# Four slots for the up weights, low parts written over the loaded weights, one low part made on GpSimd

### Which function is being tuned?

```python
def expert_block(args):
    tok, gate, e = args
    h = xf[tok]
    y = (jax.nn.silu(h @ w1[e]) * (h @ w3[e])) @ w2[e]
    return y.astype(F32) * gate[:, None]
...
x = layer_norm(DN_ALPHA * x + mix, ln1_g[l], ln1_b[l])
ffn = moe_ffn(x, router_w[l], router_bias[l], exp_w1[l], exp_w3[l], exp_w2[l], sh_w1[l], sh_w3[l], sh_w2[l])
x = layer_norm(DN_ALPHA * x + ffn, ln2_g[l], ln2_b[l])
```

### What was edited?

There are four slots for the up weights, two of them (`EARLY_UP`) loaded ahead in the stage before, and again at the stage's end. The low parts are written over the loaded weights, by a second view of the same memory as float32r, so a slot is free only when the matmuls of its expert are done. The low part of the third weight is subtracted on GpSimd. The four operations that mark an expert's tokens become one.

```diff
-    for j in range(2):
-        sp.dma_start(sb["w13"][:, 0, j], ...).then_inc(landed, 16)
-AHEAD = 3 * 16
+    for e in range(EARLY_UP):
+        for j in range(2):
+            sp.dma_start(sb["w13"][:, e, j], ...).then_inc(landed, 16)
+EARLY_UP = 2
+AHEAD = (1 + 2 * EARLY_UP) * 16
...
+def _two_views(nc, ctx, name, shape):
+    at = -(-nc.sbuf_base // 32) * 32
+    loaded = ctx.enter_context(nc.sbuf_tensor(name, shape, F32))
+    return loaded, nc.alloc_sbuf_tensor_at(name + "_lo", shape, F32R, offset=at)
...
                 def load(x):
-                    b = x.slot % 2
-                    if x.has(-2):
-                        sp.wait_ge(S["up_lo_b"], x.n - 1)
-                    if x.has(-1):
-                        sp.dma_start(w13[:, b, 0], w1[e]...).then_inc(S[f"up{b}_in"], 16)
-                        sp.dma_start(w13[:, b, 1], w3[e]...).then_inc(S[f"up{b}_in"], 16)
                     if x.has(-SLOTS):
-                        sp.wait_ge(S["dn_lo"], x.n - SLOTS + 1)
+                        sp.wait_ge(S["up_made"], x.n - SLOTS + 1)
+                    if x.has(-EARLY_UP):
+                        sp.dma_start(w13[x.slot][:, 0], w1[e]...).then_inc(S[f"up{x.slot}_in"], 16)
+                        sp.dma_start(w13[x.slot][:, 1], w3[e]...).then_inc(S[f"up{x.slot}_in"], 16)
+                    if x.has(-SLOTS):
+                        sp.wait_ge(S["down_made"], x.n - SLOTS + 1)
                     if x.has(-1):
                         sp.dma_start(w2[x.slot], w2d[e]...).then_inc(S[f"dn{x.slot}_in"], 16)
                 _laps(sp, load)
                 sp.wait_ge(S["rows_turned"], NE)
-                sp.wait_ge(S["up_lo_b"], NE - 1)
-                sp.wait_ge(S["dn_lo"], NE - SLOTS + 1)
+                sp.wait_ge(S["up_made"], NE - SLOTS + EARLY_UP)
+                sp.wait_ge(S["down_made"], NE - SLOTS + 1)
                 _load_ahead(sp, d, sb, l, S["ahead_in"])
...
+                def dn_lo(x):
+                    pool.wait_ge(S["dn_hi"], x.n + 1)
+                    pool.tensor_tensor(w2_lo[x.slot], w2[x.slot], w2_hi[:, x.slot % 2].bitcast(F32), ALU.subtract
+                                       ).then_inc(S["dn_lo"], 1)
...
                     if x.has(3):
                         gather(x + 3)
+                    dn_lo(x)
...
-                    for t in range(NT):
-                        o = dve.tensor_scalar(hot[:, b, t, :], number, posm[:, t, bass.ds(x.n, 1)], None, ALU.is_equal)
+                    dve.tensor_tensor(hot[:, b], number.unsqueeze(1).to_broadcast([P, NT, CAP]),
+                                      posm[:, :, bass.ds(x.n, 1)].to_broadcast([P, NT, CAP]), ALU.is_equal)
...
-                    dve.tensor_tensor(w13_lo[:, :, k, :], w13[:, x.slot % 2, :, k, :], w13_hi[:, :, k, :].bitcast(F32),
+                    dve.tensor_tensor(w13_lo[x.slot][:, :, k, :], w13[x.slot][:, :, k, :], w13_hi[:, :, k, :].bitcast(F32),
                                       ALU.subtract)
-                def dn_lo(x):
-                    dve.wait_ge(S["dn_hi"], x.n + 1)
-                    if x.has(-2):
-                        dve.wait_ge(S["down_made"], x.n - 1)
-                    dve.tensor_tensor(w2_lo[:, x.slot % 2], w2[x.slot], w2_hi[:, x.slot % 2].bitcast(F32), ALU.subtract)
```

More of the change, by code:

```diff
@@ L1098, in _load_ahead @@
     sp.dma_start(sb["w2_first"][:], down[bass.ds(l * NE, 1)].rearrange("o p j c -> p (o j) c")).then_inc(landed, 16)
-    for j in range(2):
-        sp.dma_start(sb["w13"][:, 0, j], up[j][bass.ds(l * NE, 1)].rearrange("o p k f -> p (o k) f")).then_inc(landed, 16)
-AHEAD = 3 * 16
+    for e in range(EARLY_UP):
+        for j in range(2):
+            sp.dma_start(sb["w13"][:, e, j], up[j][bass.ds(l * NE + e, 1)].rearrange("o p k f -> p (o k) f")).then_inc(landed, 16)
+EARLY_UP = 2
+AHEAD = (1 + 2 * EARLY_UP) * 16
 def _experts(nc, d, sb, l):
     with ExitStack() as ctx:
-        S = _named(ctx, nc, "up0_in up1_in dn0_in dn1_in dn2_in dn3_in hot_ready picked_made index_ready "
+        S = _named(ctx, nc, "up0_in up1_in up2_in up3_in dn0_in dn1_in dn2_in dn3_in hot_ready picked_made index_ready "
                             "rows0_in rows1_in rows2_in rows3_in rows_turned rows_hi_a rows_hi_b rows_lo up_hi_a up_lo_a up_hi_b up_lo_b dn_hi dn_lo "
@@ L1114, in _experts @@
         T = lambda name, shape, dt=F32: ctx.enter_context(nc.sbuf_tensor(name, shape, dt))
-        w13 = sb["w13"]
-        w2_other = T("w2", [P, SLOTS - 1, 2, D])
-        w2 = [sb["w2_first"][:]] + [w2_other[:, i] for i in range(SLOTS - 1)]
+        w13_other, w13_other_lo = _two_views(nc, ctx, "w13_other", [P, SLOTS - EARLY_UP, 2, KD, FF])
+        w2_other, w2_other_lo = _two_views(nc, ctx, "w2", [P, SLOTS - 1, 2, D])
+        w13, w13_lo = ([first[:, i] for i in range(EARLY_UP)] + [other[:, i] for i in range(SLOTS - EARLY_UP)]
+                       for first, other in ((sb["w13"], w13_other), (sb["w13_lo"], w13_other_lo)))
+        w2, w2_lo = ([first[:]] + [other[:, i] for i in range(SLOTS - 1)]
+                     for first, other in ((sb["w2_first"], w2_other), (sb["w2_first_lo"], w2_other_lo)))
         w13_hi = T("w13_hi", [P, 2, KD, FF], F32R)
         w2_hi = T("w2_hi", [P, 2, 2, D], F32R)
-        w13_lo = T("w13_lo", [P, 2, KD, FF], F32R)
-        w2_lo = T("w2_lo", [P, 2, 2, D], F32R)
         hot = T("hot", [P, 2, NT, CAP], BF16)
@@ L1148, in load @@
                     e = bass.ds(l * NE + x.n, 1)
-                    b = x.slot % 2
-                    if x.has(-2):
-                        sp.wait_ge(S["up_lo_b"], x.n - 1)
-                    if x.has(-1):
-                        sp.dma_start(w13[:, b, 0], w1[e].rearrange("o p k f -> p (o k) f")).then_inc(S[f"up{b}_in"], 16)
-                        sp.dma_start(w13[:, b, 1], w3[e].rearrange("o p k f -> p (o k) f")).then_inc(S[f"up{b}_in"], 16)
-                    if x.has(-SLOTS):
-                        sp.wait_ge(S["dn_lo"], x.n - SLOTS + 1)
+                    if x.has(-SLOTS):
+                        sp.wait_ge(S["up_made"], x.n - SLOTS + 1)
+                    if x.has(-EARLY_UP):
+                        sp.dma_start(w13[x.slot][:, 0], w1[e].rearrange("o p k f -> p (o k) f")).then_inc(S[f"up{x.slot}_in"], 16)
+                        sp.dma_start(w13[x.slot][:, 1], w3[e].rearrange("o p k f -> p (o k) f")).then_inc(S[f"up{x.slot}_in"], 16)
+                    if x.has(-SLOTS):
+                        sp.wait_ge(S["down_made"], x.n - SLOTS + 1)
                     if x.has(-1):
@@ L1235, in up @@
                         hi, lo = rowsT_hi[:, b, k, :], rowsT_lo[:, b, k, :]
-                        w_hi, w_lo = w13_hi[:, :, k, :], w13_lo[:, :, k, :]
+                        w_hi, w_lo = w13_hi[:, :, k, :], w13_lo[x.slot][:, :, k, :]
                         pe.matmul(ps_up[b][0:CAP], hi, w_hi, start=(k == 0), stop=False)
@@ L1260, in down @@
                             hi, lo = hiddenT_hi[:, b, j, :], hiddenT_lo[:, b, j, :]
-                            w_hi, w_lo = w2_hi[:, b, j, cols], w2_lo[:, b, j, cols]
+                            w_hi, w_lo = w2_hi[:, b, j, cols], w2_lo[x.slot][:, j, cols]
                             pe.matmul(y_out, hi, w_hi, start=(j == 0), stop=False)
@@ L1292, in hots @@
                         dve.wait_ge(S["picked_made"], x.n - 1)
-                    for t in range(NT):
-                        o = dve.tensor_scalar(hot[:, b, t, :], number, posm[:, t, bass.ds(x.n, 1)], None, ALU.is_equal)
-                    o.then_inc(S["hot_ready"], 1)
+                    dve.tensor_tensor(hot[:, b], number.unsqueeze(1).to_broadcast([P, NT, CAP]),
+                                      posm[:, :, bass.ds(x.n, 1)].to_broadcast([P, NT, CAP]), ALU.is_equal
+                                      ).then_inc(S["hot_ready"], 1)
                 def indices(x):
@@ L1317, in up_lo @@
                     dve.wait_ge(S["up_hi_b" if half else "up_hi_a"], x.n + 1)
-                    dve.tensor_tensor(w13_lo[:, :, k, :], w13[:, x.slot % 2, :, k, :], w13_hi[:, :, k, :].bitcast(F32),
+                    dve.tensor_tensor(w13_lo[x.slot][:, :, k, :], w13[x.slot][:, :, k, :], w13_hi[:, :, k, :].bitcast(F32),
                                       ALU.subtract).then_inc(S["up_lo_b" if half else "up_lo_a"], 1)
-                def dn_lo(x):
-                    dve.wait_ge(S["dn_hi"], x.n + 1)
-                    if x.has(-2):
-                        dve.wait_ge(S["down_made"], x.n - 1)
-                    dve.tensor_tensor(w2_lo[:, x.slot % 2], w2[x.slot], w2_hi[:, x.slot % 2].bitcast(F32), ALU.subtract
-                                      ).then_inc(S["dn_lo"], 1)
                 def rows_lo(x):
@@ L1365, in step @@
                         up_lo(x + 1, 1)
-                    dn_lo(x)
                 _laps(dve, step)
@@ L1378, in up_hi @@
                     k = slice(HALF * half, HALF * half + HALF)
-                    if not half and x.has(-1):
```

(11 more changed lines are left out.)

### What did one profiled run look like?

One profiled execution on the slowest core, in us unless ns is written; L12 is line 12 of the kernel. 1 busy time (PEld: TensorE's weight loads), 2 busy tenths in 40 slices (PEclk: granted clock), 3 DMA queues, 4 the chain that ended last, 5 costly groups with the idle time before them and its releaser, 6 DMA issues. The chain is left out here.

```text
span 2435.8 us, 32405 instructions
## 1 busy us (share of the span) xinstructions
PE 2184.9 (90%) x10840; PEld 1587.0 (65%) x10840; DVE 1637.1 (67%) x2644; ACT 1352.3 (56%) x1754; POOL 509.4 (21%) x310
## 2 busy tenths in 40 slices
PE   6999999799899999998579999997999999999956
PEld 5688756576666766766266886565766667667632
DVE  2483323588888888886545833247888888888847
ACT  3533631377677777776034355215777777777731
POOL 0001000133333333232000010002333333323310
PEclk8999999899999999999789999998999999999988
DMA  5213030599999999997721230308999999999966
GB/s 186 84 44 147 1 135 27 183 348 340 336 348 335 338 343 346 343 347 256 293 86 52 70 121 1 143 18 279 342 343 345 340 344 348 336 340 344 347 233 248
DMA packets 140860, 576.04 MB, mean 236 GB/s; under 512 B 40228, under 2 KB 65060, under 8 KB 88792
## 3 DMA queue, kind: packets, MB, share of 16 engines
q1 hardware_dynamic: 95704, 507.54, 56.8%
q0 software_dynamic: 45056, 67.22, 8.8%
HBM read 551.00 MB, written 61.37 MB: 251 GB/s over the span
## 5 line engine op out<-in xcount | busy, mean ns | idle before, releaser
L1383 ACT CAST w_hi<-w 128x2048 fp32r<-128x2048 f32 x256 | 490.9, 1918 | 349.0 <-DMA w<-exp_w 289.3
L1318 DVE TENSOR_TENSOR w_lo<-w,w_hi 128x2048 fp32r<-128x2048 f32 x256 | 584.8, 2285 | 30.3 <-ACT w_hi L1383 30.1
L1237 PE MATMUL ps_up<-w_hi,rowsT_hi 128*100 128x512 f32 x1024 | 421.3, 411 | 31.4 <-issue 20.8
L1184 POOL DMA_INDIRECT y_rows<-y,index x128 | 264.2, 2064 | 798.1 <-ACT y L1417 777.3
L1238 PE MATMUL ps_up<-w_lo,rowsT_hi 128*100 128x512 f32 x1024 | 405.7, 396 | 0.0
L1239 PE MATMUL ps_up<-w_hi,rowsT_lo 128*100 128x512 f32 x1024 | 405.2, 396 | 0.0
L1262 PE MATMUL ps_y<-w_hi,hiddenT_hi 128*100 128x512 f32 x512 | 213.4, 417 | 71.7 <-issue 66.4
L1176 POOL DMA_INDIRECT rows<-x_rows,index x128 | 194.9, 1523 | 391.3 <-DVE index L1303 307.0
L1237 PEld LDWEIGHTS ps_up<-w_hi,rowsT_hi 128*100 128x100 f32 x1024 | 173.5, 169 | 89.9 <-issue 37.0
L1325 DVE TENSOR_TENSOR w_lo<-w,w_hi 128x2048 fp32r<-128x2048 f32 x96 | 219.6, 2288 | 2.7 <-ACT w_hi L1390 2.7
L1239 PEld LDWEIGHTS ps_up<-w_hi,rowsT_lo 128*100 128x100 f32 x1024 | 169.7, 166 | 70.1
(11 more groups left out here) (222 smaller groups left out, 3783.8 us busy)
## 6 DMA issues: line engine op xcount, KB each, us to landing
w<-exp_w SPq DMA_DIRECT2D x356, 1024.0 KB, 12.3
w_first<-exp_w SPq DMA_DIRECT2D x34, 1024.0 KB, 9.3
got<-y_rows SPq DMA_DIRECT2D x8, 4096.0 KB, 12.7
wbuf<-w_in SPq DMA_DIRECT2D x16, 1024.0 KB, 5.6
w_out_sb<-w_out SPq DMA_DIRECT2D x2, 4096.0 KB, 19.4
bias<-bias_tiles SPq DMA_DIRECT2D x2, 2560.0 KB, 9.0
sh_w<-sh_w SPq DMA_DIRECT2D x4, 1024.0 KB, 9.1
x_rows<-x_sb SPq DMA_DIRECT2D x8, 512.0 KB, 2.6
```

What stands on the lines that cost most here:

```text
L1184: pool.indirect_dma_start(d["y_rows"], bass.IndirectOffsetOnAxis(ap=index[0:CAP, x.step, 1:2], axis=0), y[0:CAP, x.slot, :], None, bounds_ ...
L1237: pe.matmul(ps_up[b][0:CAP], hi, w_hi, start=(k == 0), stop=False)
L1318: dve.tensor_tensor(w13_lo[:, :, k, :], w13[:, x.slot % 2, :, k, :], w13_hi[:, :, k, :].bitcast(F32), ALU.subtract).then_inc(S["up_lo_b" i ...
L1383: act.copy(w13_hi[:, :, k, :], w13[:, x.slot % 2, :, k, :]).then_inc(S["up_hi_b" if half else "up_hi_a"], 1)
```

### How fast was the old version?

| | |
|---|---|
| median of 3 runs | 2437.12 us (2433.71 to 2442.18) |
| profiled execution | 2437.57 us, span 2435.8 us |
| TensorE matmul (PE) busy | 2184.9 us, 90% |
| VectorE (DVE) busy | 1637.1 us, 67% |
| ScalarE (ACT) busy | 1352.3 us, 56% |
| GpSimd (POOL) busy | 509.4 us, 21% |
| moved by DMA | 576.04 MB, mean 236 GB/s |

### Did it help?

Run time went up by 2.2%.

The changed kernel takes 2491.53 us (median of 4 runs, 2484.3 to 2495.59) against 2437.14 us before: the ratio is 1.0215, with a 95% interval of 1.0201 to 1.0229. It is 54 us slower, where 48 us faster was forecast. The profiled execution took 2489.44 us, its span is 2487.7 us.

The account below looks back on a forecast made before the run. Weight transfers were taken to set the pace of the expert stages, TensorE close behind. Earlier issue (36 us) and early load (12 us) gave 2437 - 48 = 2389 us, range 2345 to 2430.

Parts of the forecast that it names:

- GpSimd's work for one expert: Expert stages: subtraction 5.1 us or less, transfers 2.06 and 1.52 us, 0.7 us of issue; fills 9.4 us, just fits.
- Taking the subtraction off VectorE: Expert stages: moving the third weight's subtraction (2288 ns each) relieves an engine only 0.84 to 0.86 busy; nothing counted directly.
- A DMA share of 0.96: Expert stages' weight feed: up weights issued about one expert earlier fill the missing 4%; 0.28 us per expert, 36 us taken.
- the transfers set the pace: Expert stages: weight transfers set the pace of about 10.7 us per expert, DMA engines busy 0.93 to 0.97.
- The second expert's early load: Before each expert stage, while the queue is idle: 2 MB loaded early saves 6 us per layer, 12 us in all.
- the reload at the stage's end: End of the expert stage: reloading the second expert's weights hides mostly behind the last stores.
- The way that the prediction named for the other side: GpSimd's subtraction beside VectorE's takes 7 us or more, chain some 11.3 us per expert, about 2500 us; slower 0.12.

### Why was the prediction wrong?

The kernel became 54 us slower because a subtraction of 128x2048 was put on GpSimd beside a VectorE that for about half of each expert's time (two subtractions of 2.27 us and marks of 0.56 us in 10.7 us) reads all its operands from SBUF: the two engines' operations shut each other out. With that subtraction alone moved back to VectorE the kernel took 2438.7 us, the time before; with it alone moved to GpSimd in the old kernel, 2486.1 us.

**GpSimd's work for one expert was summed to 9.4 us and taken to fit into 10.7 us.** This is the step that failed on the side of the loss. The subtraction's own length was sized well: at most 5.1 us was estimated, 4.58 us was measured when nothing held it up. But the sum took GpSimd's row by itself, as if VectorE went on beside it. Over the whole run the subtraction came out at 5.62 us in the mean, the gather at 2.31 us (1.52 before) and the store at 2.23 us (2.06); with about 0.5 us between them that is 10.7 us, and the step in the mean was 11.0 us, against 10.67 us before (from 600 to 1080 us VectorE made 87 low parts of half an expert's up weights, against 90). The VectorE subtractions left took 2.8 to 2.9 us (2.28). If nothing at all ran side by side, 4.58 us for GpSimd's subtraction, two VectorE subtractions of 2.27 us, 0.56 us for the marks and about 1.07 us for each of the two indirect transfers would make 11.8 us; single steps in that stretch took 9.0 to 13.8 us, and in the short ones a transfer ran beside VectorE. That it was the shutting out and not GpSimd's length is shown by a run in which GpSimd wrote zeros for 4.57 us in the same place and read nothing: 2435.3 us, with VectorE's operations at their old length. Of the lost 54 us, the expert stages account for nearly all: the transfers that follow the stage are issued at 1188.2 us and not at 1162.7 in the first layer, and at 2413.9 us and not at 2361.7 in the second, 52.2 us later in all.

The Trainium skill states this rule, in "SBUF — State Buffer", section "Who interferes with whom": a VectorE instruction with two SBUF inputs contends with a GpSimd instruction that reads SBUF, and not with one that only writes. The traces agree: 4.75 us for a 2.27 us subtraction beside GpSimd's subtraction, 2.28 us beside GpSimd's writes, and 0.37 us, unstretched, for an operation with an input in PSUM.

**Taking the subtraction off VectorE was given no worth of its own.** Right in size: in the run with zeros written VectorE was rid of it too and was busy 62 to 64 us of each 100 (83 to 86 before), and the time stayed that of the old kernel. But relieving VectorE was counted as harmless, and this was where the cost came from.

**A DMA share of 0.96 was read as 4% of room, which an earlier issue would fill for 36 us.** This failed too, and would have failed without GpSimd. With four slots and the subtraction back on VectorE, the up weights were issued about 12 us earlier, ScalarE still waited 109.5 us per 480 us for them, as against 102.3 us, and the rate from 600 to 1080 us was 339 GB/s, as against 341. An earlier issue made a longer queue. The premise of that step, that the transfers set the pace, held: with the third weight no longer loaded after the fourth expert, the old kernel took 2312.2 us. It was known in the prediction and not carried through: if the rate is the limit, only fewer bytes help.

The Trainium skill, "DMA: Bandwidth & Descriptors", section "Specifications", gives about 358 GB/s as the limit of HBM for one core. The best 100 us looked at in these traces (500 to 600 us of the run with zeros written) had 357 GB/s, which is close to it, though 40 us within it had 366, which is above; the rest of the stage had mostly 330 to 350.

**The second expert's early load was to give 12 us.** Not seen. The run with all of the change but GpSimd's subtraction took 2438.7 us and the one with zeros written, which has the same early load, 2435.3 us, where the old kernel run beside them took 2439.5 us; both intervals of the ratio (0.9985 to 1.002 and 0.997 to 1.0001) hold 1. The early 2 MB bought a stock: with the subtraction back on VectorE, TensorE ran at 9.7 us per expert from 500 to 540 us, and then the waits were as before. Why 6 us per layer didn't stay at the end of the stage isn't shown. A rate lower by 0.6%, as between 341 and 339 GB/s, would take 4 us of a 700 us stage, by estimate, but the run with zeros written had 345 GB/s and shows no 12 us either. That the reload at the stage's end hides is borne out: the transfers after the first layer's stage are issued 9.6 us after GpSimd begins the stage's last store, whether 3 MB are reloaded (old kernel, 1153.1 and 1162.7 us) or 5 MB (subtraction back on VectorE, 1154.1 and 1163.6 us; changed kernel, 1178.6 and 1188.2 us).

The way that the prediction named for the other side, GpSimd's subtraction stretched to 7 us beside VectorE's, its chain at 11.3 us and the time at about 2500 us, named the right place and came close in time, the latter partly by luck: the subtraction came to 5.6 us, the transfers and VectorE's operations grew as well, which it did not count, and the 12 us of early load that it took off did not show. Slower was given 12% in all, with no reason stated. The rows that it drew on have no subtraction of GpSimd beside a two-input operation of VectorE; but the gathers, 1.07 us at their shortest and 2.43 us at others in the same trace, already hinted at waits that no semaphore explained.

### What carries over to other kernels?

Before work goes from VectorE to GpSimd, add up both engines' operations that read SBUF as if they ran on one engine: on VectorE's side those with two inputs there, and, as the marks with one tile and a column of scalars showed here, not only those. If the sum passes the step's time, expect the move to cost, however idle GpSimd looks, but take the cost itself as less than the sum says (11.8 us here, where the step took 11.0 in the mean). Operations with an input in PSUM weren't stretched here, and GpSimd's pure writes stretched none. And when an engine waits for loads whose queue is busy nearly all the time (0.93 to 0.97 here), ask whether bytes or issue times are short: leave out a part of the bytes in one run; if that gives the time back, more slots may only make a longer queue, as they did here.

### What was not expected of the hardware?

Indirect transfers that GpSimd issues are held up by VectorE's operations as well, but only one way. GpSimd and VectorE in the kernel before:

```profile
649.88 2.28 DVE L1318 TENSOR_TENSOR w_lo<-w,w_hi 128x2048 fp32r<-128x2048 f32 x1
649.96 3.15 POOL L1176 DMA_INDIRECT rows<-x_rows,index  x1 [0.89 <-issue]
...
682.21 1.07 POOL L1176 DMA_INDIRECT rows<-x_rows,index  x1 [0.84 <-issue]
682.28 2.28 DVE L1318 TENSOR_TENSOR w_lo<-w,w_hi 128x2048 fp32r<-128x2048 f32 x1
```

The gather that begins 0.08 us after VectorE's subtraction takes 3.15 us, as long as the rest of the subtraction and 1 us more; the one that begins 0.07 us before it takes 1.07 us. VectorE's subtraction takes 2.28 us both times.

The shutting out also reaches operations that read only one tile and a column of scalars: in the old kernel with only the subtraction moved, four bf16 mark operations begun under GpSimd's subtraction took 5.07 us together, against 0.71 to 0.99 us in the old kernel itself.

A busy share of the DMA engines of 0.93 to 1.00 stood beside rates of about 330 to 350 GB/s without an order that would tell one from the other: in the run with the subtraction back on VectorE 0.98 went with 346 GB/s, in the changed kernel 0.98 with 336. In these runs the share didn't tell how much room was left.
